# Up projection of a gated feed-forward block by seven half products with nested sums, and a down projection added to the residual two PSUM banks at a time

**Trace summary.** The page is one execution under the profiler, slowest core; times in us unless marked ns, Lnnn a source line. Parts: engine busy times, 40 slices in busy tenths (PEclk is TensorE's granted clock), DMA queues, the critical chain, the costliest instruction groups (busy, mean ns, idle before and its releaser), DMA issues.

```text
span 1627.1 us, 23324 instructions
## 1 busy us (share of the span) xinstructions
PE 1576.9 (97%) x10088; PEld 1533.3 (94%) x10088; DVE 752.5 (46%) x956; ACT 327.8 (20%) x541; POOL 558.2 (34%) x282
## 2 busy tenths in 40 slices
PE   7999999999999999999999999999999999999992
PEld 7988888889999999989999999999999999999992
DVE  7665444433231154455434444343344534467555
ACT  5025444443000021122110101001010100113211
POOL 2331311223343433334343433433333434343330
PEclk9999999999999999999999999999999999999996
DMA  6410211101111132121111111111111111111102
GB/s 236 132 37 15 83 69 40 34 27 46 46 40 52 39 111 87 52 66 39 52 39 53 39 52 39 52 40 53 39 52 39 45 47 52 40 44 49 39 14 107
DMA packets 27879, 91.11 MB, mean 56 GB/s; under 512 B 4472, under 2 KB 4480, under 8 KB 27656
## 3 DMA queue, kind: packets, MB, share of 16 engines
q1 hardware_dynamic: 24904, 79.86, 15.7%
q10 hardware_dynamic: 2880, 9.84, 1.6%
HBM read 83.00 MB, written 9.83 MB: 57 GB/s over the span
## 4 chain that ended last, share of the span: by engine, by line
PE 93%; DVE 3%; issue 2%; DMA 1%; ACT 1%; SPq 0%; DVEq 0%
PE ps L524 73%; PE ps L536 4%; PE ps L538 4%; PE ps L537 4%; PE ps L659 2%; PE ps L681 2%; PE ps L633 2%; DMA x_in<-xT 1%; DVE acc L1082 1%; DVE x_res L1448 1%; DVE h_lo L1022 1%; DVE rms L1114 0%; DVE rms L1037 0%; PE ps L601 0%; DVE acc L1031 0%
## 5 line engine op out<-in xcount | busy, mean ns | idle before, releaser
L493 POOL TENSOR_TENSOR w_hi<-w_raw,zero 128x1024 fp32r<-128x1024 f32 x122 | 230.8, 1892 | 1006.6 <-PE ps L524 734.0
L524 PE MATMUL ps<-h_hi,w_hi 128*128 128x352 f32 x1536 | 332.8, 325 | 6.5 <-DVE gap L1036 2.9
L524 PE MATMUL ps<-h_hi,w_lo 128*128 128x352 f32 x1536 | 331.0, 323 | 0.0
L524 PE MATMUL ps<-h_lo,w_hi 128*128 128x352 f32 x1536 | 330.7, 323 | 0.0
L495 POOL TENSOR_TENSOR w_lo<-w_raw,w_hi 128x1024 fp32r<-128x1024 f32 x122 | 325.5, 2668 | 9.6
L524 PEld LDWEIGHTS ps<-h_hi,w_hi 128*128 128x128 f32 x1536 | 261.2, 189 | 9.4 <-issue 9.4
L524 PEld LDWEIGHTS ps<-h_hi,w_lo 128*128 128x128 f32 x1536 | 263.8, 188 | 0.0
L524 PEld LDWEIGHTS ps<-h_lo,w_hi 128*128 128x128 f32 x1536 | 260.8, 188 | 0.0
L1332 DVE TENSOR_TENSOR x_res<-ps,x_res 128x1056 f32<-128x1056 f32 x96 | 120.6, 1256 | 148.2 <-PE ps L524 148.2
L536 PE MATMUL ps<-h_hi,w_hi 128*128 128x352 f32 x480 | 160.3, 334 | 10.1 <-DVE w_lo L1064 8.7
L538 PE MATMUL ps<-h_hi,w_lo 128*128 128x352 f32 x480 | 155.1, 323 | 0.0
(11 more groups left out here) (169 smaller groups left out, 1726.0 us busy)
## 6 DMA issues: line engine op xcount, KB each, us to landing
w_raw<-w_stream SPq DMA_DIRECT2D x124, 512.0 KB, 3.6
x_in<-xT SPq DMA_DIRECT2D x8, 528.0 KB, 9.1
x_res<-xT ACTq DMA_DIRECT2D x8, 528.0 KB, 6.6
o_y<-x_res ACTq DMA_DIRECT2D x8, 528.0 KB, 2.9
bias_lines<-bias_line SPq DMA_DIRECT2D x1, 3072.0 KB
bias_sb<-bias_lines SPq DMA_DIRECT2D x4, 640.0 KB, 5.1
o_v<-vT SPq DMA_DIRECT2D x4, 272.0 KB, 2.1
o_k<-kT SPq DMA_DIRECT2D x4, 272.0 KB, 2.5
```

The source lines that it names most:

```text
L493: pool.tensor_tensor(w_hi[k][:], w_raw[k][:], zero[:].broadcast_to([P, KT * P]), ALU.add).then_inc(w_hi_done, 1)
L524: mm = pe.matmul(out[:, c, :], w, x[:, c * CW:(c + 1) * CW], start=first and n == 0, stop=last and n == 2)
```

**Timings so far.**

- median of three runs: 1628.57 us
- the profiled execution: 1629.12 us
- its span, first to last instruction: 1627.1 us
- PE matmul busy, number of matmuls: 1576.9 us, 10088
- DVE, ACT, POOL busy: 752.5, 327.8, 558.2 us
- mean granted TensorE clock: 0.990

**Computes.**

```python
def conv_ffn(h, buf, w_up, w_dw, b_dw, w_down):
    L = h.shape[1]
    up = h @ w_up                                   # (T, 1024) @ (1024, 2 * 2816)
    a, b = jnp.split(up, 2, axis=-1)
    full = jnp.concatenate([buf, a], axis=1)
    conv = b_dw + sum(full[:, t:t + L] * w_dw[t] for t in range(CONV_W))
    y = (jax.nn.gelu(conv) * b) @ w_down            # (T, 2816) @ (2816, 1024)
    return y, full[:, -(CONV_W - 1):]
...
x = x + merged @ w_out
ffn_out, new_conv = conv_ffn(rmsnorm(x, g_ffn), conv_buf, w_up, w_dw, b_dw, w_down)
x = x + ffn_out
```

**Modification.**

**Up projection.** The product of one f tile is seen as two by two blocks: the weight's two output tiles (a and b) by two halves of the 1024 input channels, the input's two halves of channels by two halves of 528 frames. Seven half products replace eight (Winograd's form of Strassen's product, whose sums nest). Each half product has four input tiles and two chunks of 264 frames: 24 matmuls, 168 for an f tile. The seven right-hand operands (`op_hi`, `op_lo`, 528 columns by four tiles each) are made once, during and after the output projection; two of them (5 and 6) after it. The order of the output tiles of that projection becomes 0, 4, 1, 5, 2, 6, 3, 7 (`OUT_ORDER`), so that both halves of the channels come in pairs. The seven left-hand operands ("pieces", 512 columns) are made for each f tile: four sums on POOL, seven high parts on ACT, seven low parts on POOL.

**Nested sums.** Half products 2, 4, 5 and 6 add in PSUM onto what stands there, after ACT has copied the intermediate value out (`copy_p1`, `copy_p5`, `copy_u2`); DVE adds the rest (`read_p2`, `read_u3`, `read_p3`, `read_u4`). The scaling by the norm comes after (`scale_a`, `scale_b`).

**Down projection.** It is cut into 24 units of six matmuls, one per output tile and chunk of 352 frames, each in a bank of its own. DVE adds two units (704 columns) by one instruction (`down_add`), twelve for a group where eight of 1056 columns stood.

**Order.** A list of frames (`FRAMES`), U for an f tile and D for a group's down projection, sets the order on all engines: U0 U1, then U(2g) D(g-1) U(2g+1), and at the end U20 U21 D9 D10. The convolution, GELU, `mid` and split of an f tile ("pending") run on DVE and ACT within the next frame. Weights are loaded as halves of 256 KB. The norm is taken in three parts within the first U frame. The first D frame is D0.

```diff
+HT = T // 2
+HW = HT // 2
+HK = KT // 2
+PRODUCTS = 7
...
+ROLES = "XVXWXVX"
+HALVES = (2, 0, 1, 3)
+PIECES_DOWN = 4
+UNITS = CH * KT
+FRAMES = [("U", 0), ("U", 1)]
+for _g in range(1, GROUPS - 1):
+    FRAMES += [("U", 2 * _g), ("D", _g - 1), ("U", 2 * _g + 1)]
+FRAMES += [("U", FT - 2), ("U", FT - 1), ("D", GROUPS - 2), ("D", GROUPS - 1)]
...
+    def region(self, i):
+        return {"X": self.x, "V": 2, "W": 1}[ROLES[i]]
+    def unit_bank(self, u):
+        return 2 * (1, 3 - self.x, 2, self.x)[u % 8 // 2] + u % 2
...
+                pool.wait_ge(piece_hi_done, q + 1)
+                pool.tensor_tensor(piece_lo(q), x, piece_hi(q).bitcast(F32), ALU.subtract).then_inc(piece_split, 1)
...
+            def up_pieces(n, fr):
...
+                a21, a11, a12, a22 = (half_raw(h) for h in range(4))
+                total1, total2 = piece_total(q + 1), piece_total(q + 2)
+                piece_low(q, a11)
+                pool.wait_ge(half_loaded[0], 16 * n + 16)
+                pool.wait_ge(half_loaded[3], 16 * n + 16)
+                slot_free(q + 1)
+                pool.tensor_tensor(total1, a21, a22, ALU.add).then_inc(piece_sum, 1)
+                pool.wait_ge(piece_sum, sums + 1)
+                pool.tensor_tensor(a21, a11, a21, ALU.subtract).then_inc(piece_sum, 1)
+                slot_free(q + 2)
+                pool.tensor_tensor(total2, total1, a11, ALU.subtract).then_inc(piece_sum, 1)
+                pool.wait_ge(piece_sum, sums + 3)
+                piece_low(q + 1, total1)
...
+                pool.wait_ge(piece_split, q + 1)
+                pool.tensor_tensor(a11, a12, total2, ALU.subtract).then_inc(piece_sum, 1)
+                pool.wait_ge(piece_sum, sums + 4)
+                piece_low(q + 2, total2)
+                piece_low(q + 3, a12)
+                piece_low(q + 4, a21)
+                piece_low(q + 5, a11)
+                piece_low(q + 6, a22)
...
+                pe.wait_ge(piece_split, q + 1)
...
+                if free_product(fr, i) > 0:
+                    pe.wait_ge(ffn_read, free_product(fr, i))
+                if i in (2, 4, 5):
+                    pe.wait_ge(ffn_copied, 3 * f + {2: 1, 4: 3, 5: 2}[i])
+                opens = i in (0, 1, 3)
+                for b in range(HK):
...
+                    for n, (w, x) in enumerate(((w_h, op_hi), (w_h, op_lo), (w_l, op_hi))):
+                        for c in range(2):
+                            mm = pe.matmul(region(fr, i, c), w[:, col], x[i][:, b, c * HW:(c + 1) * HW],
...
                 pe.wait_ge(mid_split, 2 * g + 2)
-                for m in range(KT):
-                    k = m // 4
-                    if m % 4 == 0:
-                        tile_ready(ffn_down(g) + k)
-                    product((job + m, job + m - 1), k, mid_hi, mid_lo, x0=2 * (g % 2), w0=2 * (m % 4), n=2
...
+                for u in range(UNITS):
...
+                    if u % (2 * CH) == 0:
+                        pe.wait_ge(piece_split, q + 1)
+                    pe.wait_ge(ffn_read, free_unit(fr, u))
+                    out = bank(fr.unit_bank(u), CW)
...
+                    for b in range(2):
...
+                        x_h, x_l = (x[mid_slot(2 * g + b)][:, c * CW:(c + 1) * CW] for x in (mid_hi, mid_lo))
+                        pe.matmul(out, piece_hi(q)[:, col], x_h, start=b == 0, stop=False)
+                        pe.matmul(out, piece_hi(q)[:, col], x_l, start=False, stop=False)
+                        mm = pe.matmul(out, piece_lo(q)[:, col], x_h, start=False, stop=b == 1)
+                    mm.then_inc(ffn_done, 1)
...
+            up(0, 0, ready=(2, 5))
+            up(0, 1, ready=(1, 5))
+            up(0, 2, ready=(4, 5))
+            up(0, 3, ready=(3, 5))
+            norm2(0, bank(0, CW))
+            norm2(1, bank(1, CW))
+            up(0, 4, ready=(5, 5))
+            pe.wait_ge(root_done, 4)
+            norm2(2, bank(0, CW))
+            up(0, 5, ready=(21, 1))
+            up(0, 6, ready=(25, 1))
+            pe.wait_ge(root_done, 6)
+            for fr in FRAME[1:]:
+                if fr.kind == "U":
+                    for i in range(PRODUCTS):
+                        up(fr.n, i)
+                else:
+                    down(fr.n)
...
+            pending = 0
+            for fr in FRAME[1:]:
+                pieces_upto(fr.piece + 4)
+                if fr.kind == "U":
+                    if pending is not None:
+                        ffn_conv0(pending)
+                    copy_p1(fr.n)
+                    pieces_upto(fr.piece + 5)
+                    copy_p5(fr.n)
+                    pieces_upto(fr.piece + 6)
+                    if pending is not None:
+                        ffn_gelu(pending)
+                    copy_u2(fr.n)
+                    pieces_upto(fr.piece + 7)
+                    if pending is not None:
+                        ffn_mid_hi(pending)
+                    pending = fr.n
+                else:
+                    if pending is not None:
+                        ffn_conv0(pending)
+                        pieces_upto(fr.piece + 5)
+                        ffn_gelu(pending)
+                        ffn_mid_hi(pending)
+                    pending = None
+                pieces_upto(fr.piece + fr.pieces + 3)
...
+                add_to_residual(k, J_OUT + n)
+                dve.wait_ge(evacuated, J_OUT + n + 1)
+                if n % 2 == 0:
+                    dve.wait_ge(y_made, i + 1)
+                    op_add(1, i, op_sum_at(1, i), rms[:, HT:T], None, rms[:, 0:HT], ALU.subtract)
+                    op_low(1, i, 5 * i + 1)
+                    op_low(0, i, 5 * i + 2, left, k)
+                else:
+                    op_add(4, i, op_sum_at(4, i), right, k, rms[:, HT:T], ALU.subtract)
+                    dve.wait_ge(op_sum, 3 * i + 2)
+                    op_add(2, i, op_sum_at(2, i), op_sum_at(4, i), None, rms[:, 0:HT], ALU.add)
+                    op_low(3, i, 5 * i + 3, left, k)
+                    op_low(2, i, 5 * i + 4)
+                    op_low(4, i, 5 * i + 5)
+                if n < KT - 1:
+                    add_squares(KT + n)
...
+            def read_p2(f):
+                up_done(f, 3)
+                copied(f, 1)
...
+                dve.tensor_tensor(a_left, b_part(f, False), product_out(UP[f], 3), ALU.add).then_inc(ffn_read, 1)
...
+                fr = DOWN[g]
+                dve.wait_ge(ffn_done, fr.event + 2 * r + 2)
...
+                dve.tensor_tensor(x, out, x, ALU.add).then_inc(ffn_read, 1)
...
+            op_low(5, 0, 5 * HK + 1, x_res[:, HK, HT:T], HK)
+            add_squares(KT + KT - 1)
+            for i in range(1, HK):
+                op_low(5, i, 5 * HK + i + 1, x_res[:, HK + i, HT:T], HK + i)
+            late_sum(0)
...
+            late_sum(1)
+            late_low(0)
+            read_p2(0)
+            late_low(1)
+            late_sum(2)
+            read_u3(0)
+            late_low(2)
+            late_sum(3)
+            invert2(0)
+            late_low(3)
+            read_p3(0)
+            invert2(1)
+            invert2(2)
...
+            scale_a(0)
...
+            def up_frame(f, pending):
+                if pending is not None:
+                    scale_b(pending)
+                    read_u4(pending)
+                    ffn_conv(pending)
+                    ffn_mid(pending)
+                    ffn_lo(pending)
+                read_p2(f)
+                read_u3(f)
+                read_p3(f)
+                scale_a(f)
+            def down_frame(g, pending):
+                if pending is not None:
+                    scale_b(pending)
+                    read_u4(pending)
+                lows = 0
+                for r in range(UNITS // 2):
+                    down_add(g, r)
+                    if pending is not None:
+                        if r == 1:
+                            ffn_conv(pending)
+                        if r == 2:
+                            ffn_mid(pending)
+                        if r == 4:
+                            ffn_lo(pending)
+                    if g == GROUPS - 2 and r == UNITS // 2 - 2:
+                        low_p()
```

More of the change, by code:

```diff
@@ new lines, in pieces_upto @@
+            def pieces_upto(count):
+                while issued[0] < min(count, PIECES):
+                    q = issued[0]
+                    n = next(n for n, fr in enumerate(FRAME) if q < fr.piece + fr.pieces)
+                    fr = FRAME[n]
+                    i = q - fr.piece
+                    sums = {1: 1, 2: 3, 4: 2, 5: 4}
+                    h = {0: 1, 1: None, 2: None, 3: 2, 4: 0, 5: 1, 6: 3}[i] if fr.kind == "U" else HALVES[i]
+                    if fr.kind == "U" and i in sums:
+                        act.wait_ge(piece_sum, up_sums(fr) + sums[i])
+                    else:
+                        act.wait_ge(half_loaded[h], 16 * n + 16)
+                    if h is not None:
+                        if q < 4:
+                            act.wait_ge(tile_done, S_FFN - 1 + q // 2 - S_JOB)
```

(48 more changed lines are left out.)

464 lines of the change are left out of this document (318 added, 146 removed).

**After the run.** Faster: a run takes 3.2% less time than it did.

The changed kernel takes **1577.49 us**, the median of four runs (1574.55, 1576.91, 1578.06 and 2137.29 us), against 1629.13 us for the kernel before on the same chip. In the run of 2137.29 us TensorE was granted only 0.654 of its clock, in the others 0.985 to 0.988; the ratio of the two kernels without that run is 0.9678, with a 95% interval of 0.9659 to 0.9697. The forecast was 1588.3 us with a range of 1562 to 1620 us. The profiled execution took 1578.06 us, its span 1576.3 us, 51.06 us less than the 1629.12 us of the execution profiled before.

What follows compares the result with a forecast made beforehand. PE's unbroken run of matmuls was taken to bound the kernel, by their number and spacing. 1629.1 - 50.2 (up) - 4.6 (down) + 7.5 (start) + 1.5 (clock) + 2 (U frames) + 3 (D frames) = 1588.3 us, range 1562 to 1620.

Steps and rivals of the forecast that it cites:

- The up projection: Feed-forward up matmuls: 3168 at 161.9 ns become 3696 at 125.2 ns, -50.2 us (-64.2 to -24.3).
- the excess: Time between matmul starts beyond columns / 2.4 GHz: 15.2 ns at 352 columns, taken as fixed for each matmul.
- the middle value: Up matmuls of 264 columns: 125.2 ns, chosen between 121.4 and 132.2 ns because the loads stay as large.
- The down projection: 1584 matmuls as before, units of six in one bank, at 159.0 ns: -4.6 us, bounds 0 and -4.6.
- The start: Start of the up projection: four PE stalls, 12.5 us against 5.0, +7.5 us; one pause's low clock, +1.5 us.
- U frames: Up projection frames: DVE's turn 18 to 19 of 21 us, `copy_u2` tightest; +2 us for all 22.
- D frames: Down projection frames: DVE's adds and convolution delay PE's eighth pair; ten frames, 0.3 us each, +3 us, bounds 0 and +10.
- The end of the block: PE waits some 1.5 us for all adds before the next projection, 1.86 us before: 0, bounds -3 and +3.
- Ahead of the block: Up to the output projection's end: the prediction priced no change there.
- (a): Rival: the weight load sets the matmul spacing at 161.9 ns, +135.6 us, 1724 us; slower above 136.2 ns; chance 0.11.
- (b): Rival: DVE and POOL can't run at once, 20.6 of 21.0 us in twelve U frames; 1617 us; chance 0.17.
- (c): Rival: no excess at 264 columns, 110.0 ns for each up matmul, 56.2 us less, 1532 us; chance 0.06.

Runs made afterwards that it cites:

- e1: Kernel before, with runs of 96 matmuls at each of several widths added at the end of PE's program: 122.0 ns at 264 columns in one bank.
- e3: Changed kernel, roots before operand 6's high parts, first reciprocal behind the last low part, U1's first copy ahead of the convolution: 1575.56 us, ratio 0.9674.
- e2: Changed kernel with the high parts of operand 6 behind the first two roots in ACT's order: 1576.33 us in one run.
- e5: Changed kernel without one of the three terms of the up projection (low weights with high input): 1499.96 us in one run.
- e6: Changed kernel with four more POOL passes in each U frame, whose result nobody uses: 1593.66 us in one run.
- e4: Changed kernel with each half product's twelve matmuls of one bank first, then the other's, new weights for each matmul: 1571.88 us, ratio 0.9653.

**Why the prediction was right, point by point.**

**The bound and the sum's frame held.** PE's unbroken run was the right thing to count: the distance between starts times the number of matmuls gives a gain of 63.3 us for the two projections, and 12.2 us of losses ahead of and at the start of the block make it 51.1.

**The up projection, -50.2 forecast, -60.9 measured.** The step that missed is "taken as a fixed time for each matmul, the excess gives 125.2 ns". The excess fell from 15.2 to 12.3 ns with the width, and e1 shows that it does so by itself. The measured 122.3 ns lies inside the bounds of 121.4 and 132.2 and close to the lower one, the excess in proportion. The reason that I gave for the middle value, loads as large as they are, found no support: with the same load the excess is 12.0, 15.0 and 16.8 ns by width, and the size of a load can at most be seen in the floor at 112 ns. The term was mis-sized by 10.7 us, the largest error of the sum.

**The down projection, -4.6 forecast, -2.4 measured.** A unit of six in one bank was worth 1.5 ns for a matmul, not the 2.9 ns of the earlier trace rows. It is inside the bounds. The down projection's part of the change alone wasn't run.

**The start, +9.0 forecast (7.5 and 1.5 for the clock), +10.1 measured.** Three of the four waits came: 3.78 us for the root, where 2.8 was counted, 1.16 for the low part of operand 6, where it was 2.3, 1.85 for U1's copy, where it was 3.4. The fourth, `copy_u2`, didn't show here but did in e3, and two waits for POOL's low parts, 1.2 us, weren't foreseen. That the sum came out is in good part luck: the waits were 8.0 us instead of 10.6, the low clock cost 3.8 us instead of 1.5, in two stretches where I had counted one, and what remains, where only the norm's products were counted, was 3.3 us instead of 1.9. And the picture of four separate stalls was wrong. e2 and e3 took three of them away or shortened them, and nearly all of the time stayed: they behave as one delay, for which DVE's queue is the best account, shown at whichever step PE reaches first.

**U frames, +2 forecast, and D frames, +3: both 0 measured.** PE doesn't wait once in 653 us. The room of about 3 us that I gave the slowest chain of pieces is near the 3 to 4 us for a U frame that e5 and e6 show for all engines together. The D frame's eighth pair, which I had 0.3 us late, is in time.

**The end of the block, 0 forecast, 0 measured.** PE waits 1.85 us for DVE's last add, in place of the 1.86 us of the earlier trace rows.

**Ahead of the block, 0 forecast, +2.1 measured.** The output projection ended later. The same point lies 0.65 to 2.6 us earlier in e2, e3 and e4 than in this kernel, though nothing ahead of it was changed in them; in all six variants of the change it lies at 693.7 to 696.0 us. So most of it is no effect of the edit.

**The rivals.** (a), the weight load sets the spacing: if the floor is the load's, it lies at 112 ns, below the 122 of these matmuls, and the sign's turning point of 136.2 ns is far off. (b), DVE and POOL can't run at once: that their passes delay each other is seen in both kernels (4.17 / 3 = 1.39 us for a pass of 0.77 at the start, 2.66 us for one of 1.32 in the earlier trace rows). With the Trainium skill's exclusive lock (SBUF — State Buffer, Who interferes with whom) these rows agree. What fell is the sum made from it: by e5 and e6 some 3 to 4 us are to spare in a U frame, and not 0.4. The sum took one U frame for itself, 20.6 of 21.0 us, but pieces are made ahead of their use, and a period of two U frames and one D frame is what must fit: POOL is busy for 39.24 and DVE for 35.00 of 64.19 us, both counted with what they wait for each other. (c), the excess is gone at 264: it is 12.0 ns in e1 with every other engine out of the way.

**Errors that cancelled.** Against the profiled execution the forecast was 10.2 us high. 10.7 us come from the up projection and 5 from stalls of the frames that didn't come; the other way went 2.2 us of the down projection, 1.1 of the start and 2.1 ahead of the block.

**What to carry to other kernels.**

When a change makes matmuls narrower and more numerous, the price of one at the new width decides, and it is cheap to measure: 96 matmuls of each width behind the program's own, and the distance between first starts. Several short waits of one engine in a start-up phase may be a single delay in another engine's queue, as the runs here suggest. Move one of them: if another of the same length appears, add up the work in the queue that they share, and shorten that. And whether two engines that disturb each other keep up is a question for the whole period of the schedule, with what is made ahead; taking work from PE and giving work to POOL bounded the room from both sides in two runs.

**What the runs showed of the hardware.**

- A `float32r` matmul with a new 128 by 128 load costs 111.9, 122.0, 161.7 and 230.1 ns from start to start for 176, 264, 352 and 512 columns at the full clock. The excess over columns / 2.4 GHz grows with the width (12.0, 15.0, 16.8 ns). I hadn't expected either that or that 128 and 176 columns cost the same.
- 128 columns take 215 ns at half the clock and 111 at the full one, while for 352 columns half the clock has no excess at all (293.3 ns).
- Sharing a load's weights between two successive matmuls saves no load: the changed kernel has as many loads as matmuls (10616). One bank in a row with new weights each time, against two banks in turn with shared weights, is 0.4 to 0.9 ns faster at 264 columns and 1.7 ns slower at 352.
